# Attention of a hybrid trunk: the 64-row heads take the four-tile order, full-row fills, and share their sums with GpSimd

## The diff under test

The 64-row heads run the loop of the 96-row heads: values behind u = 1, 5, 9, 13, fills in halves. A fill is one matmul over all 128 rows per half, where it was two over 64 rows. Seven of the 17 tiles are summed by GpSimd into the other `acc`, the others by VectorE behind the runs of tiles, and VectorE adds the two shares. Fills go three steps ahead in all heads, the first block takes those of the second in its own loop, and the turns of the sums move from u = 4 and 8 (96-row heads) or 2 and 4 (64-row heads) to behind the values of u = 1 and 5.

```diff
+    POOL_TILES = [4, 5, 8, 9, 12, 13, 14]
+    RUN_ENDS = (1, 5, 9, 13)
...
+        def pool_tiles(B):
+            return list(range(NKT)) if is_mla(B // PER) else POOL_TILES
+        def dve_tiles(B):
+            return [] if is_mla(B // PER) else [t for t in range(NKT) if t not in POOL_TILES]
...
+        def wait_summed(eng, B):
+            eng.wait_ge(q["pool_acc_done"], pool_sums(B + 1) + START)
+            eng.wait_ge(q["acc_done"], dve_sums(B + 1) + START)
+        def add(eng, B, t):
+            on_pool = t in pool_tiles(B)
+            tiles = pool_tiles(B) if on_pool else dve_tiles(B)
+            k = tiles.index(t)
+            if k == 0:
+                return
+            shared = on_pool and not is_mla(B // PER)
+            sums = acc[(B + shared) % 2]
+            eng.wait_ge(q["exp_done"], B * NKT + t + 1 + START)
+            prob = Pb[(B * NKT + t) % NPB]
+            if k == 1:
+                if shared:
+                    eng.wait_ge(q["den_turned"], 2 * B + START)
...
-        AHEAD = 2
+        AHEAD = 3
         def in_halves(B):
-            return 1 <= B < NMLA * PER
+            return 1 <= B < NSB
...
+        def fills_at(B, u):
+            if B == 0 and u < NKT - AHEAD:
+                first = u + max(0, (u - 2) // 4)
+                made = [(1, first)] + ([(1, first + 1)] if u in RUN_ENDS[1:] else [])
+            else:
+                r = u + AHEAD
+                made = [(B + 1, r) if r < NKT else (B + 2, r - NKT)]
+            return [to for to in made if to[0] < NSB]
+        def adds_after(u):
+            return {1: (15, 16), 5: (1, 2, 3), 9: (6, 7), 13: (10, 11)}.get(u, ())
...
# in TensorE's fill
-                        if is_mla(h):
-                            qt, kt = tile_queries(Q1[par][0:QK, :], b, t), K1[par][0:QK, k0:k0 + 512]
-                        elif c == 0:
-                            qt, kt = tile_queries(Q1[par][0:HD, :], b, t), K1[par][0:HD, k0:k0 + 512]
-                        else:
-                            qt, kt = tile_queries(Q2[par][HD:P, :], b, t), K1[par][HD:P, k0:k0 + 512]
+                        qt, kt = tile_queries(Q1[par][rows, :], b, t), K1[par][rows, k0:k0 + 512]
...
# TensorE's loop, now for all heads
+                for u in range(NKT):
+                    for to in fills_at(B, u)[:1]:
+                        fill_ahead(to)
+                    if B * NKT + u >= 2:
+                        pe.wait_ge(q["exp_done"], B * NKT + u - 1 + START)
+                    scores(B, u)
...
+                    for to in fills_at(B, u)[1:]:
+                        fill_ahead(to)
+                    if B and u == 9:
+                        turn(B - 1)
+                    if B and u == 1:
+                        for v in range(NKT - 5, NKT):
+                            pv(B - 1, v)
+                    elif u in (5, 9, 13):
+                        for v in range(u - 5, u - 1):
+                            pv(B, v)
+                    if B and u == 1:
...
                         turn_sums(B - 1, 0)
-                    if u == 4:
+                    if B and u == 5:
                         turn_sums(B - 1, 1)
...
# VectorE
+            def add_shares(B):
+                dve.wait_ge(q["pool_acc_done"], pool_sums(B + 1) + START)
+                dve.wait_ge(q["acc_done"], dve_sums(B + 1) - 1 + START)
+                dve.tensor_tensor(acc[B % 2][:, :], acc[B % 2][:, :], acc[(B + 1) % 2][:, :], ALU.add).then_inc(q["acc_done"], 1)
...
                 for u in range(NKT):
+                    if B and u in (2, 6):
+                        sum_keys(B - 1, u // 4)
+                        if u == 6:
+                            inverse(B - 1)
+                    for to in fills_at(B, u):
                         reduce(*to)
                         if to[1] == NKT - 1:
-                            maxima(B + 1)
-                    if u - 1 in DVE_ADDS and not is_mla(h):
-                        add(dve, B, u - 1)
+                            maxima(to[0])
+                    of = B - (u == 1)
+                    if of >= 0 and not is_mla(of // PER):
+                        for t in adds_after(u):
+                            add(dve, of, t)
+                        if u == 1:
+                            add_shares(of)
```

More of the change, by code:

```diff
@@ L1928, in attention_phase @@
     NT_Q = QB // P
-    DVE_ADDS = list(range(1, NKT))
-    NADD = len(DVE_ADDS)
     NPB = 6
     RM = QK + 1
+    POOL_TILES = [4, 5, 8, 9, 12, 13, 14]
+    RUN_ENDS = (1, 5, 9, 13)
     def is_mla(h):
@@ L1972, in loads @@
             return head_loads(l, h, part)
-        def wait_added(eng, B, k):
-            if is_mla(B // PER):
-                eng.wait_ge(q["pool_acc_done"], B * NADD + k + START)
-            else:
[L1979 to L1990, removed]
+        def pool_tiles(B):
+            return list(range(NKT)) if is_mla(B // PER) else POOL_TILES
@@ new lines, in dve_tiles, with pool_sums, dve_sums, wait_added @@
+        def dve_tiles(B):
+            return [] if is_mla(B // PER) else [t for t in range(NKT) if t not in POOL_TILES]
+        def pool_sums(B):
+            return min(B, NMLA * PER) * (NKT - 1) + max(0, B - NMLA * PER) * (len(POOL_TILES) - 1)
+        def dve_sums(B):
+            return max(0, B - NMLA * PER) * (NKT - len(POOL_TILES))
+        def wait_added(eng, B, t):
+            if t in pool_tiles(B):
+                eng.wait_ge(q["pool_acc_done"], pool_sums(B) + max(1, pool_tiles(B).index(t)) + START)
+            else:
+                eng.wait_ge(q["acc_done"], dve_sums(B) + max(1, dve_tiles(B).index(t)) + START)
@@ new lines, in wait_summed @@
+        def wait_summed(eng, B):
[14 more added lines that the diff above has]
+                    eng.wait_ge(q["den_turned"], 2 * B + START)
+                elif B >= 2:
@@ L1991, in add @@
                     eng.wait_ge(q["den_turned"], 2 * B - 2 + START)
-                ins = eng.tensor_tensor(sums[:, :], Pb[(unit - 1) % NPB][:, :], prob[:, :], ALU.add)
+                    if dve_sums(B) and not on_pool:
+                        eng.wait_ge(q["acc_done"], dve_sums(B) + START)
+                ins = eng.tensor_tensor(sums[:, :], Pb[(B * NKT + tiles[0]) % NPB][:, :], prob[:, :], ALU.add)
             else:
+                wait_added(eng, B, tiles[k - 1])
                 ins = eng.tensor_tensor(sums[:, :], sums[:, :], prob[:, :], ALU.add)
-            ins.then_inc(q["pool_acc_done" if is_mla(B // PER) else "acc_done"], 1)
@@ L1997, in attention_phase @@
-        AHEAD = 2
+            ins.then_inc(q["pool_acc_done" if on_pool else "acc_done"], 1)
+        AHEAD = 3
         def in_halves(B):
-            return 1 <= B < NMLA * PER
+            return 1 <= B < NSB
         def filled(B, r):
[L2005 to L2019, removed]
+            return r if B == 0 else NKT + 2 * (B - 1) * NKT + 2 * r
+        def fills_at(B, u):
[6 more added lines that the diff above has]
+            return [to for to in made if to[0] < NSB]
@@ L2164, in _ @@
                 for B in range((h - 2) * PER, (h - 1) * PER):
-                    for u in DVE_ADDS:
-                        if is_mla(B // PER):
-                            add(pool, B, u)
+                    for t in pool_tiles(B):
+                        add(pool, B, t)
                 pool.wait_ge(q["st_done"], (h - 1) * PER * NKT + START)
@@ L2173, in _ @@
                 load(h)
+            for B in range((NH - 2) * PER, NSB):
+                for t in pool_tiles(B):
+                    add(pool, B, t)
         @block.tensor
@@ L2180, in fill @@
                 h, b = divmod(B, PER)
-                par = h % 2
+                par, rows = h % 2, slice(0, QK if is_mla(h) else P)
                 if B == 0:
@@ L2189, in fill @@
                 if r == 0:
-                    for i in range(NT_Q):
-                        t = i if in_halves(B) else i // 2 + i % 2 * (NT_Q // 2)
-                        if in_halves(B) and i == NT_Q // 2:
+                    for t in range(NT_Q):
+                        if in_halves(B) and t == NT_Q // 2:
                             mm.then_inc(q["p1_done"], 1)
                             pe.wait_ge(q["red_done"], filled(B, r) + START)
-                        if is_mla(h):
-                            qt, kt = tile_queries(Q1[par][0:QK, :], b, t), K1[par][0:QK, LAT:KEYS]
-                        elif t < NT_Q // 2:
-                            qt, kt = tile_queries(Q1[par][0:HD, :], b, t), K1[par][0:HD, LAT:KEYS]
-                        else:
-                            qt, kt = tile_queries(Q2[par][HD:P, :], b, t), K1[par][HD:P, LAT:KEYS]
+                        qt, kt = tile_queries(Q1[par][rows, :], b, t), K1[par][rows, LAT:KEYS]
                         mm = pe.matmul(out[:, t * P:(t + 1) * P], qt, kt, start=True, stop=True)
@@ L2243, in turn_sums @@
                 else:
-                    wait_added(pe, B, NADD)
+                    wait_summed(pe, B)
                     if B:
```

(41 more changed lines are left out.)

## What the kernel has to compute

```python
def one_block(qblk):
    s = jnp.einsum('bqgrd,bkgd->bgrqk', qblk, k).astype(jnp.float32) * scale
    p = jax.nn.softmax(s, axis=-1).astype(v.dtype)
    return jnp.einsum('bgrqk,bkgd->bqgrd', p, v)
# 2048 queries over 2176 keys (context, then latents); values 64 wide
# heads 0-3 (latent attention): 96 rows of query and key; heads 4-7 (grouped queries): 64 rows
```

## The kernel as it stood

| | |
|---|---|
| median of 3 runs | 3751.77 us (3749.61 to 3754.15) |
| profiled execution | 3749.09 us, span 3747.4 us |
| TensorE matmul busy | 3491.5 us (93%) |
| VectorE busy | 2660.9 us (71%) |
| ScalarE busy | 1470.5 us (39%) |
| GpSimd busy | 788.7 us (21%) |
| two blocks of a 96-row head, 1071.90 to 1171.10 us | TensorE 99.19, VectorE 55.52, GpSimd 79.87 us busy |
| two blocks of a 64-row head, 1408.90 to 1496.00 us | TensorE 86.48, VectorE 81.31, GpSimd 4.20 us busy |
| one sum of 128x1024 (line 1994) | VectorE 1215 ns, GpSimd 2407 ns in the mean |

### One profiled run, no edit

One profiled execution on the slowest core, in us unless ns is written; L12 is line 12 of the kernel. 1 busy time (PEld: TensorE's weight loads), 2 busy tenths in 40 slices (PEclk: granted clock), 3 DMA queues, 4 the chain that ended last, 5 costly groups with the idle time before them and its releaser, 6 DMA issues. The chain is left out here.

```text
span 3747.4 us, 49792 instructions
## 1 busy us (share of the span) xinstructions
PE 3491.5 (93%) x17409; PEld 2495.0 (67%) x17409; DVE 2660.9 (71%) x5078; ACT 1470.5 (39%) x3062; POOL 788.7 (21%) x519
## 2 busy tenths in 40 slices
PE   6999999688999999989969999996889999999899
PEld 4988788565566554548869887885656665544587
DVE  4549978786455489967735499787865554999676
ACT  4631134492344444441146311343924443444311
POOL 0000000003677810001100000000038787000010
PEclk8999999797999999989979999997979999999899
DMA  7535468616312222124455354686141221320243
GB/s 247 201 132 178 159 181 229 156 33 185 117 56 58 47 47 61 33 79 157 167 157 200 134 178 158 181 230 156 32 94 50 69 49 31 72 48 14 99 170 133
DMA packets 337539, 447.50 MB, mean 119 GB/s; under 512 B 129248, under 2 KB 267904, under 8 KB 320672
## 3 DMA queue, kind: packets, MB, share of 16 engines
q1 hardware_dynamic: 318048, 322.28, 27.9%
q0 software_dynamic: 17216, 122.17, 12.1%
q10 hardware_dynamic: 2048, 0.14, 0.0%
HBM read 290.46 MB, written 153.90 MB: 119 GB/s over the span
## 5 line engine op out<-in xcount | busy, mean ns | idle before, releaser
L2457 ACT ACTIVATE attn_Pb<-attn_ST 128x1024 f32<-128x1024 f32 x544 | 548.3, 1026 | 890.6 <-PE attn_ST L2279 500.0
L1994 POOL TENSOR_TENSOR attn_acc<-attn_acc,attn_Pb 128x1024 f32<-128x1024 f32 x240 | 577.8, 2407 | 145.7 <-ACT attn_Pb L2457 132.9
L2293 PE MATMUL attn_OT<-attn_Pb,attn_V 128*64 128x512 f32 x2176 | 513.8, 603 | 0.0
L2483 DVE TENSOR_REDUCE attn_mx<-attn_p 128x1 f32<-128x512 f32 x448 | 287.9, 684 | 310.1 <-PE attn_p L2215 309.3
L2492 DVE TENSOR_REDUCE attn_mx<-attn_p 128x1 f32<-128x1024 f32 x272 | 331.7, 1219 | 100.5 <-PE attn_p L2215 96.1
L1080 DVE SCALAR_TENSOR_TENSOR gate_GY<-gate_win,w_in_fw,gate_GY 128x1096 f32<-128x1096 f32 x240 | 310.7, 1352 | 0.4
L1994 DVE TENSOR_TENSOR attn_acc<-attn_acc,attn_Pb 128x1024 f32<-128x1024 f32 x240 | 291.5, 1215 | 27.3 <-ACT attn_Pb L2457 26.7
L2293 PEld LDWEIGHTS attn_OT<-attn_Pb,attn_V 128*64 128x64 f32 x2176 | 138.1, 136 | 249.4 <-issue 203.7
L619 PE MATMUL chan_b<-w_in_turned,w_in_hi 128*128 128x256 f32 x896 | 257.4, 287 | 17.6 <-DVE chan_hl L835 12.7
L620 PE MATMUL chan_b<-w_in_turned,w_in_lo 128*128 128x256 f32 x896 | 254.5, 284 | 0.0
L621 PE MATMUL chan_b<-chan_hl,w_in_hi 128*128 128x256 f32 x896 | 253.5, 283 | 0.0
(11 more groups left out here) (396 smaller groups left out, 7420.5 us busy)
## 6 DMA issues: line engine op xcount, KB each, us to landing
w_in_turned<-scratch_HT POOLq DMA_DIRECT2D x66, 1024.0 KB, 5.4
scratch_HT<-w_in_turned SPq DMA_DIRECT2D x34, 512.0 KB, 3.1
scratch_HT<-chan_hl SPq DMA_DIRECT2D x34, 512.0 KB, 4.8
scratch_G<-gate_GT SPq DMA_DIRECT2D x34, 512.0 KB, 2.9
out_G<-scratch_G SPq DMA_DIRECT2D x30, 512.0 KB, 4.7
scratch_QM<-head_QST SPq DMA_DIRECT2D x34, 384.0 KB, 3.7
scratch_KM<-head_KST SPq DMA_DIRECT2D x34, 384.0 KB, 4.8
w_in_raw<-in_w_in SPq DMA_DIRECT2D x96, 128.0 KB, 3.1
```

The lines of the kernel that those rows point to most:

```text
L1994: ins = eng.tensor_tensor(sums[:, :], sums[:, :], prob[:, :], ALU.add)
L2293: mm = pe.matmul(OT[o * HD:(o + 1) * HD, :], V[par][:, kt, :], Pb[unit % NPB][:, o * 512:(o + 1) * 512], start=(kt == 0), stop=(kt == NKT ...
L2457: act.activation(Pb[unit % NPB][:, :], ST[unit % 2][:, :], ACT.Exp).then_inc(q["exp_done"], 1)
L2483: ins = dve.tensor_reduce(mx[B % 2][:, t, 2 * w + c:2 * w + c + 1], half, AX.X, ALU.max)
```

## Forecast, written ahead of the run

The prediction took TensorE to bound the 64-row heads, with VectorE close behind. A gain of 27 us from the order, less 16 for waits of fills, plus 4 in the 96-row heads, made 15 us net: 3737 us, range 3705 to 3768.

## Measured

New time over old: 1.0201, so slower.

The kernel takes 3826.1 us (median, 3824.09 to 3832.71) against 3751.68 us before: a ratio of 1.0201, with a 95% interval of 1.0183 to 1.0219. It is 2% slower, about 74 us.

The account below looks back on a forecast made before the run.

Parts of the forecast that it names:

- the price of a VectorE sum: 64-row heads: each VectorE sum was taken at 1.215 us, three sums in one pause at 3.65 us.
- the rival: 64-row heads: simultaneous GpSimd and VectorE sums, VectorE's ten about 1.7 us each, kernel about 3775 us; slower by over 0.2%: 0.23.
- the price of the fills' waits: 64-row heads: fills waiting for VectorE were to cost about 1 us per block, 16 us in all.
- VectorE's busy time: 64-row heads, runs of four tiles: fills in halves cost VectorE 1.37 us per tile where TensorE needs 1.38, no slack.
- The pauses: 64-row heads, while TensorE multiplies values: three VectorE sums, 3.65 us, were to fill a pause of 3.59 us.
- The gain of the order: 64-row heads on TensorE: less switching between fills, scores and values saves 1.7 us per block, 27 us over 16 blocks.
- Two terms: 64-row heads: four tiles were to take 9.21 us in the new order instead of 9.60 us before.
- The 96-row heads: Their turns leave the score runs and the row of maxima comes one tile earlier: a gain of some 4 us.

## Review

### Why the prediction was wrong

The main cause of the slowdown: in the 64-row heads VectorE's sums and GpSimd's sums run at the same time and hold each other up, and the fills (the matmuls that give the maxima of the next block) wait for VectorE. Four of VectorE's ten sums in a block take 2.6 to 3.2 us instead of 1.22 us. A single wait that lets GpSimd begin its pairs only behind VectorE's took the kernel from 2.01% to 0.75% slower than before and a 64-row block from 47.59 to 44.24 us. Leaving GpSimd's sums out altogether gave the same, 44.23 us.

The blocks of the 64-row heads add up, from 42.65 us before to 47.59 us after:

| part | us per 64-row block | run that shows it |
|---|---|---|
| the order of TensorE's work, with some waits behind key sums | -1.23 | GpSimd's pairs behind VectorE's, reductions of half the columns: 41.42 |
| fills that wait for reductions and key sums | +2.82 | GpSimd's pairs behind VectorE's, reductions whole: 44.24 |
| sums of two engines upon each other | +3.35 | as changed: 47.59 |

A key sum is the 0.69 us reduction from which VectorE makes denominators, two in a block. Point by point:

- The forecast was a gain of 15 us, 3737 us in a range of 3705 to 3768; 3826.1 us was measured. The step that failed first is the price of a VectorE sum: 1.215 us was taken for all ten, from a stretch in which GpSimd was idle. Contention was named as the rival, with 3775 us, but only as the less likely case, and some 50 us too low. It put 5 us more of VectorE's time on a block and let VectorE set the pace; the two pairs took 7.3 us more (6.43 and 5.95 us instead of 2.56 each), and yet in two blocks of 95.17 us VectorE was busy for 85.32 and TensorE for 88.80 us. Neither was full: the long sums delayed the fills behind them.
- Contention alone does not explain the miss. Without it the kernel was still 0.75% slower than before, which is about 3780 us and above the range. The second step that failed is the price of the fills' waits, below.
- The trace of before could have settled the price of a sum beside GpSimd. There VectorE has one other operation with two inputs from the same memory, a subtraction of 128x1024 in the 96-row heads, where GpSimd sums. Of its 16 instances in the two layers, eight lie outside GpSimd's sums and take 1.21 to 1.23 us, eight overlap one and take 3.00 to 3.15 us. VectorE's timeline of before, and GpSimd's:

```profile
1042.54 1.23 DVE L2540 TENSOR_TENSOR ahead_lo<-w_in_raw,ahead_hi 128x1024 fp32r<-128x1024 f32 x1
...
1049.39 3.00 DVE L2540 TENSOR_TENSOR ahead_lo<-w_in_raw,ahead_hi 128x1024 fp32r<-128x1024 f32 x1
```

```profile
1032.38 9.76 POOL L1994 TENSOR_TENSOR attn_acc<-attn_acc,attn_Pb 128x1024 f32<-128x1024 f32 x4 [3.14 <-ACT attn_Pb L2457]
1044.02 10.60 POOL L1994 TENSOR_TENSOR attn_acc<-attn_acc,attn_Pb 128x1024 f32<-128x1024 f32 x4 [1.88 <-ACT attn_Pb L2457]
```

  The first falls between two groups of GpSimd's (1042.14 to 1044.02) and takes 1.23 us; the second lies within a group and takes 3.00 us, and that group of four takes 10.60 instead of 9.76 us. Two pairs of sums per block that meet GpSimd's, four sums at some 1.8 us more each, about 7 us of VectorE's time, were there to be priced.
- The Trainium skill, "SBUF — State Buffer", section "Who interferes with whom", states that a VectorE instruction with two SBUF inputs contends with a GpSimd instruction that reads SBUF. This case's traces agree: 1.22 us alone, 2.6 to 3.2 us beside GpSimd. The section also states that reductions do not contend on this chip; VectorE's reductions of 512 columns took 0.68 to 0.69 us in the mean, beside a busy GpSimd and without, but they read PSUM, so no run here shows it for an input in SBUF.
- The waits of fills were put at about 1 us a block; without the contention they come to at least 2.82 us. VectorE's busy time was read rightly, 1.37 us per tile against TensorE's 1.38, but busy time is not the loop. The second half of a fill can't start until VectorE has been through both halves of the fill before, and that ends later than TensorE comes round: every other fill in a run of four tiles takes 0.72 instead of 0.47 us, while VectorE itself is idle for part of the run. Cutting the reductions to half the columns removed it (0.47 us again). Cutting the two key sums alone took 0.87 us off a block; the two causes overlap, as about 0.35 us of waits behind whole key sums stayed when only the reductions were cut.
- The pauses, in which TensorE multiplies values and makes no fills, were judged too tight: three sums of 3.65 us against a pause of 3.59. Leaving out eight of VectorE's ten sums, with GpSimd's out too, left the block at 44.24 us. At 1.22 us each they cost nothing.
- The gain of the order was put at 1.7 us a block, from the rows of the 96-row heads; the mechanism is real, but with reductions of half the columns it measured 1.23 us against the kernel before, and 0.85 us against the kernel before with its reductions halved too. For 16 blocks that is 14 to 20 us and not 27. Without the 0.35 us of waits that stayed it would be 1.2 to 1.6 us a block, an estimate. Two terms were mis-sized: the 42.65 us of before held 0.38 us of waits for VectorE, which halving its reductions took off, and four tiles without waits took 9.27 us where 9.21 were added up.
- The 96-row heads were to win 4 us; they won next to nothing (49.7 us a block in both kernels; from their first copy of an output to their last, 0.3 us in layer 1 and 0.2 us in layer 2).
- Of the 75 us between the two traces' spans, 67.6 us lie in the 64-row heads. The rest, some 7 us, lies ahead of the 64-row heads, in the start of the attention and its first block in both layers; in layer 1 the attention also began 1.9 us later. In the trace of after TensorE stands idle for 10.69 us before its first score, where two fills of the next block ran before and 5.35 us stayed idle. In layer 1, behind that pause, the granted clock was 0.51 (1.2 GHz) between 910 and 915 us, where it was 1.00 (2.4 GHz) before. At the lower level a pair of score matmuls takes 0.85 instead of 0.46 us to its successor, from the first score for 6.9 us after and 4.2 us before; that is about 1.3 us of the 7, an estimate. How much the pause itself makes was not tried.

### What to carry to other kernels

Before work is moved to an idle engine, look in the trace for an instruction with the same kinds of operands that already runs beside that engine, and take its time, not the time it has alone. Two engines that hold each other up need not be parted for good: here one wait that set their sums one behind the other gave back some 45 us, and GpSimd's sums then cost nothing against leaving them out (3785.24 and 3784.31 us). And where a buffer passes between two engines in halves, as a fill does here, price the way round (fill, reduction of both halves, next fill of the same half), since equal busy times per tile still left 0.25 us of waiting in every other fill.

### What the runs showed of the hardware

The two engines' sums run almost one after the other when they meet. Two VectorE sums alone take 2.56 us and two of GpSimd's 4.90 us, 7.46 us together; met, both pairs were over in 6.76 us (1493.04 to 1499.80). VectorE pays most: 2.56 became 6.43 us, while GpSimd's 4.90 became 5.67 us. The four sums one by one (minimum, median and maximum in ns, then first and last start):

```profile
L2023 POOL TENSOR_TENSOR attn_acc<-attn_acc,attn_Pb x2: 2369/2766/3162, 1493.0 to 1495.5; 128x1024 f32<-128x1024 f32 x2
L2023 DVE TENSOR_TENSOR attn_acc<-attn_acc,attn_Pb x2: 3119/3164/3208, 1493.4 to 1496.6; 128x1024 f32<-128x1024 f32 x2
```

They end in turn: GpSimd's first at 1495.4, VectorE's first at 1496.5, GpSimd's second at 1498.7, VectorE's second at 1499.8. VectorE's end 1.1 us behind GpSimd's and GpSimd's second 2.2 us behind VectorE's first, nearly the 1.22 and 2.4 us that a sum takes alone: as if each began only when the other engine's was over.

The old fill, two 64-row matmuls of 512 columns that start at the same time (3 ns apart) on the two halves of the rows, is hardly shorter than two 128-row matmuls in a row. In TensorE's timeline of before:

```profile
1430.88 0.50 PE L2215 MATMUL attn_p<-attn_K,attn_Q 64*128 64x512 f32 x2
...
1431.32 1.94 PE L2293 MATMUL attn_OT<-attn_Pb,attn_V 128*64 128x512 f32 x8
```

It gives way to its successor after 0.44 us, against 0.46 us for the new form without waits.
